# Reordering the stage borders of a two-block transformer kernel

## The chip, the cores and the metric

The kernel runs on one core of one Trainium2 chip. The metric is the time of one execution on the device in microseconds (us), the median of several runs. In the profile PE is TensorE's matmuls, PEld its weight loads, DVE is VectorE, ACT is ScalarE, POOL is GpSimd, and SP is SyncE, which here only issues DMAs.

## The reference

One sequence of 256 tokens of width 2048 in fp32 runs through two blocks. Only what the change touches is kept here.

```python
# first block: 2 layers of 16 heads of 128 (6 dilated with rotary, 6 neighbourhood, 4 memory)
mem_n = rms_norm(mem, mem_norm_g)
for l in range(2):
    z = rms_norm(x, norm_g[l]) @ w_in[l]        # q, k, v, gate of each head
    o = attention(heads of z, mem_n @ w_mem_kv[l])
    x = x + (o * silu(gate)) @ w_out[l]
x = rms_norm(x, final_g)
# second block
z = rms_norm(x, norm1_w) @ w_in                 # state-space input, q, k, v, two gates
dt = exp(log_step); mag = exp(lr * dt)          # 64 groups x 64 states
ab = mag * (cos(li * dt), sin(li * dt))         # and (ab - 1) / (lr + i li), small elementwise chains
y_ssm = scan(...); y = gelu(y); y_ssm = y * sigmoid(y @ w_glu + b_glu)
y_attn = diff_attention(q, k, v)                # 8 heads
m = sigmoid(gs) * (y_ssm @ w_proj_ssm) + sigmoid(ga) * (y_attn @ w_proj_attn)
x = x + m @ w_out
h = rms_norm(x, norm2_w); x = x + (silu(h @ w_gate) * (h @ w_up)) @ w_down
```

## The kernel before

Each engine has its own instruction list, written out by hand; semaphores join them. Nothing is scheduled at run time, so the order in each list is the order of the work on that engine.

All weights are streamed from HBM in chunks of 128 x 1024 (eight 128 x 128 tiles) into a ring of four buffers `w_raw`. A product keeps fp32 precision by splitting both operands: ACT writes the high part of a chunk (`split_hi`, L753; L745 for the first four chunks), DVE subtracts it from the raw chunk and writes the low part (`split_lo`, L1393; L1386 for the first four), and PE multiplies high by high, high by low and low by high. In a joined chunk (`chunk_joined`, L2191 and L2192) high and low part of x lie side by side, and each weight tile costs one matmul of 512 columns and one of 256; a plain chunk (`chunk`, L2179 to L2181) has three matmuls of 256 columns for each tile. Both wait for the chunk's low part (`w_lo_ready`), and set `w_free` when done, which lets SP load the buffer again and ACT split it. So PE, DVE and ACT pass each chunk along, and DVE's list also holds everything that empties PSUM (`evac`), the softmax, the norms and the rotary turns (`evac_rope`).

The first block works in periods, one a head (`head_period` on each engine, layer `l`, head `h`): eight chunks for q, k, v and the gate of this head, and between them on PE the scores (`attn_scores`), the transposes of the probabilities (`attn_turn`, L2225) and the values of the head before. Sixteen periods and then the output product (`out_block`) make a layer. The first period of a layer has the root of the norm as well: column sums on PE, `norm_root` on ACT (a logarithm, then an exponential, each with its table), `norm_tail` on DVE. The first memory head has a second norm of that kind. In layer 1 the tables of the state space are also built, a few tiles a period (`tile` on PE and ACT, `tile_turns` and `tile_lags` on DVE).

In layer 0 DVE also works out the parameters of the state space, in five chains of 10 to 19 instructions on 128 x 32 values, each of which waits for the one before: `step_sizes` (L1301 to L1316, 17 instructions), `turn_counts` (10), `magnitudes` (L1320 to L1328, 19), `input_terms` (10) and `input_factors` (13). They run in periods 1, 2 and 3 (counted from 0), through the argument `extra`: ahead of `split_lo(p, 2)` or ahead of `split_lo(p, 4)`. ACT evaluates two sines for them in period 2 (`turned`).

After the first block come the q, k, v products of the second (`head_2`, with `output_sums` for the norm of an earlier head's result), the gates (`gates`), the product inside the state space's output (P_GLU), the two projections (P_PROJ, `mix`), the output product and the feed-forward, which ends with `ffn_down`: DVE adds the product to `res` (L2083 and L2084), and SP stores four column blocks at a time.

```python
def split_lo(p, c, parts=(0, 1)):          # DVE; split_hi on ACT has the same order
    for s in parts:
        n = 2 * c + s
        dve.wait_ge(w_hi_ready, 8 * p + n + 1)
        dve.tensor_tensor(w_lo[:, n % RING, :], w_raw[:, n % RING, :],
                          w_hi[:, n % RING, :].bitcast(F32), ALU.subtract).then_inc(w_lo_ready, 1)
```

Of the kernel before, what the change touches and what calls it, by code (L numbers as in the profile page):

```python
# [14 lines left out]
P = 128  # L15
T = 256
NQ = T // P
D = 2048
# [53 lines left out]
def build(nc, ap, out):  # L72
    ctx = ExitStack()
    with ctx:
# [59 lines left out]
        zeros = part(1, 2, pair)  # L134
# [23 lines left out]
        ssm_t = mem_in.rearrange("p a b -> p (a b)").rearrange("p (a b) -> p a b", a=16)  # L158
# [249 lines left out]
        FIRST_SPLITS = {0: (0,), CH - 1: (1, 2), KT - 1: (3,)}  # L408
# [35 lines left out]
        def _(sp):  # L444
# [75 lines left out]
            for k in range(4):  # L520
                sp.wait_ge(down_used, 4 * (N_GROUPS - 1) + k + 1)
                sp.dma_start(out[:, 4 * k:4 * k + 4, :], res[:, 4 * k:4 * k + 4, :]).then_inc(out_stored, 16)
            sp.wait_ge(out_stored, 64)
# [3 lines left out]
        def _(pool):  # L527
# [3 lines left out]
            pool.memset(zeros[:], 0.0).then_inc(pad_zeroed, 1)  # L531
# [15 lines left out]
            pool.wait_ge(pad_zeroed, 2)  # L547
# [73 lines left out]
            pool.tensor_tensor(sq_sum[:], zeros[:], zeros[:], ALU.add).then_inc(sq_summed, 1)  # L621
# [114 lines left out]
        def _(act):  # L736
# [129 lines left out]
            def head_period(p, l, h, bias_src, norm=False, mem=None, mem_next=True, prev=True, prev2=True, last=False,  # L866
                            turned=False, den=False, mem_norm=False, ct=0, odd=False):
                g = l * HEADS + h
                first = norm and l == 0
                if not first:  # L870
                    split_hi(p, 1)
                if turned:
                    act.wait_ge(param_sums, 1)
                    act.activation(ssm_t2[:, 0, :], ssm_f[:, 0, :], ACT.Sin, scale=TURN)
                    act.activation(ssm_t2[:, 1, :], ssm_f[:, 0, :], ACT.Sin, scale=TURN / 2).then_inc(param_func, 1)
# [4 lines left out]
                split_hi(p, 2)  # L880
                if first:
                    x_squares(2)
                    x_squares(3)
                if mem_norm:
                    norm_root(NORM_AT[0] + 7, 2)
                if den:
                    act.wait_ge(den_ready, 1)
                    act.dma_start(t_vec[:], ap["t_vec"]).then_inc(t_vec_landed, 16)
                    act.dma_start(mem_in[:], ap["mem"][:, 0:2, :]).then_inc(mem_landed, 16)
# [4 lines left out]
                split_hi(p, 3)  # L894
                if first:
# [29 lines left out]
            x_squares(1)  # L925
            act.wait_ge(consts_landed, 7 * 16)

            for l in range(DEPTH):
# [9 lines left out]
                head_period(p0 + 1, l, 1, ap["dil_bias"], prev2=False, odd=True)  # L938
                if l == 0:
                    head_period(p0 + 2, l, 2, ap["dil_bias"], turned=True)  # L940
                    head_period(p0 + 3, l, 3, ap["dil_bias"])
                    head_period(p0 + 4, l, 4, ap["dil_bias"], mem=0, den=True)
# [41 lines left out]
                for c in range(1, 4):  # L984
                    split_hi(po, c + 1, (1,) if c == 1 else (0, 1))
# [105 lines left out]
            norm_root(N0 + 1, ROOT_AT[DEPTH] + 1)  # L1091
            norm_root(N0 + 9, ROOT_AT[DEPTH] + 2)
# [123 lines left out]
            for c in range(4):  # L1216
                split_hi(P_PROJ, c + 1, (1,) if c == 0 else (0, 1))
                mix_upper(c)
# [64 lines left out]
        def _(dve):  # L1283
# [248 lines left out]
            def head_period(p, l, h, kind, norm=False, mem=None, prev=True, prev2=True, extra=(None, None),  # L1532
                            mem_norm=False, last=False):
# [5 lines left out]
                if prev:  # L1539
# [19 lines left out]
                if norm:  # L1559
# [7 lines left out]
                    halves_sum(k_t[:], p, 1)  # L1567
                    norm_tail(rstd[:], NORM_AT[l])
# [4 lines left out]
                if norm and l == 0:  # L1573
                    split_lo(p, 4, (1,))
# [4 lines left out]
                else:  # L1579
                    evac(k_t[:] if kind == "mem" else q_t[:], p, 0, rstd_m[:] if kind == "mem" else rstd[:], l == 0)  # L1580
                if prev:
# [7 lines left out]
                if prev:  # L1589
# [7 lines left out]
                if extra[1] is not None:  # L1597
                    extra[1]()
                if l == 1:
                    tile_turns(2 * h + 1)  # L1600
                if not (norm and l == 0):
                    split_lo(p, 4)
                evac(q_t[:] if kind == "mem" else v_t[:], p, 2, rstd[:], True)
                if l == 1:
                    tile_lags(2 * h + 1, 1, last)

# [9 lines left out]
            for l in range(DEPTH):  # L1616
# [12 lines left out]
                with dve.Fori(4 if l == 0 else 2, N_DIL) as h:  # L1629
                    head_period(p0 + h, l, h, "dil", mem=h - 4 if l == 0 else None)  # L1630
                with dve.Fori(na0, m0) as h:
                    head_period(p0 + h, l, h, "na", mem=h - 4 if l == 0 else None)
# [21 lines left out]
                for c in range(1, 4):  # L1654
                    split_lo(po, c + 1, (1,) if c == 1 else (0, 1))
# [172 lines left out]
            rstd_of(p_ps[:, 0, :], rstd1, N0)  # L1828
            dve.wait_ge(norm_step, N0 + 6)
            dve.tensor_tensor(nt[:], rstd1, rstd1, ALU.mult).then_inc(norm_step, 1)  # L1830
            dve.wait_ge(norm_step, N0 + 7)
            dve.tensor_tensor(nt[:], nt[:], p_ps[:, 1, :], ALU.mult).then_inc(norm_step, 1)
            dve.wait_ge(norm_step, N0 + 8)
            dve.tensor_scalar(nv[:], nt[:], 1.0 / D, EPS, ALU.mult, ALU.add).then_inc(norm_step, 1)
            norm_tail(rstd[:], N0 + 8)
            dve.wait_ge(norm_step, N0 + 14)
            dve.tensor_tensor(rstd[:], rstd[:], rstd1, ALU.mult).then_inc(norm_step, 1)
            dve.wait_ge(norm_step, N0 + 15)
# [192 lines left out]
            for c in range(4):  # L2031
                split_lo(P_PROJ, c + 1, (1,) if c == 0 else (0, 1))
# [134 lines left out]
        def _(pe):  # L2167
# [106 lines left out]
            def first_jobs(p):  # L2274

                pe.wait_ge(z_free, 2)
                for s in range(2):
                    for c in range(2):
                        chunk_joined(z_ps[c], p, 2 * s + c, range(CH * s, CH * (s + 1)), x_both, s == 0, s == 1,
                            (lambda kt: pe.wait_ge(x_lo_ready, kt + 1)) if c == 0 else None).then_inc(w_free, 1)  # L2280
# [177 lines left out]

            def head_2(i, prev=True, prev2=True, sums=False):
# [11 lines left out]
                if prev2:  # L2471
                    output_sums(i)
                job2(p, 2, x_hi, x_lo, ring=4)
# [42 lines left out]
            def gates(p, j, first=False, attn=None):  # L2516
                for c in range(4):
                    job2(p, c, x_hi, x_lo)
                    if attn is not None:
# [3 lines left out]
                        if c == 1:  # L2523
                            if prev:
                                scores2(i, True)
                            output_sums(i)
# [308 lines left out]
```

## Time and profile before

| | |
|---|---|
| median of 3 runs | 2434.28 us (2433.3 to 2437.17) |
| profiled execution | 2435.06 us, span 2433.4 us |
| PE busy | 2404.1 us (99% of the span) |
| DVE busy | 1712.9 us (70%) |
| ACT busy | 1223.4 us (50%) |
| POOL busy | 527.3 us (22%) |
| mean granted clock of TensorE | 0.997 of full speed |
| DMA | 485.07 MB, 199 GB/s on the mean |

The span is the stretch of the profiled execution that holds all instructions; the 1.66 us between it and the execution's time lie around it. Times in the rows count from the start of the span. PE's busy time is a union: the end of a matmul is modelled and overlaps the next one's start, so that the gaps tell more than the share.

### The profile page before, as it was taken

What the parts mean: (1) busy time and instruction counts of PE and PEld (TensorE: products, weight loads), DVE (VectorE), ACT (ScalarE), POOL (GpSimd) and SP (SyncE); (2) the same over time, 40 slices, a digit from 0 to 9 for tenths busy, and PEclk for the clock granted to TensorE, in tenths of its full rate; (3) what the DMA queues carried; (4) which work ended last, traced back from release to release, by engine and by line L of the source; (5) the groups of instructions that cost most, each with busy time, mean ns of one, the idle gap of its engine ahead of it and who ended that gap; (6) DMA issues with size and microseconds to landing.
All of it is one profiled execution on the core that took longest, in us unless ns stands there. A gap on an engine that the chain in (4) does not pass through costs nothing.

```text
span 2433.4 us, 45170 instructions
## 1 busy us (share of the span) xinstructions
PE 2404.1 (99%) x15288; PEld 2173.7 (89%) x15288; DVE 1712.9 (70%) x2649; ACT 1223.4 (50%) x1838; POOL 527.3 (22%) x1003
## 2 busy tenths in 40 slices
PE   8999999999999999999999999999999999999999
PEld 7888888989999999999999999998888888888888
DVE  8977776668888887678888875666555555555555
ACT  5455454455666665566665444444444444444442
POOL 2310032246767773210011221111000000000000
PEclk9999999999999999999999999999999999999999
DMA  7765566656666665555557876766777677777774
GB/s 243 218 201 198 189 216 209 188 184 202 198 204 209 200 196 179 187 185 196 167 189 245 262 219 223 228 201 179 204 191 191 191 192 190 190 190 192 190 190 147
DMA packets 257100, 485.07 MB, mean 199 GB/s; under 512 B 23688, under 2 KB 171860, under 8 KB 256736
## 3 DMA queue, kind: packets, MB, share of 16 engines
q1 hardware_dynamic: 216064, 415.66, 56.2%
q10 hardware_dynamic: 29632, 35.30, 4.5%
q0 software_dynamic: 11296, 32.68, 4.4%
q8 instruction: 67, 1.10, 0.2%
q14 instruction: 41, 0.34, 0.0%
HBM read 455.20 MB, written 31.08 MB: 200 GB/s over the span
## 4 chain that ended last, share of the span: by engine, by line
PE 85%; DVE 8%; issue 3%; ACT 3%; DMA 0%; ACTq 0%; DVEq 0%; SPq 0%; POOL 0%; POOLq 0%
PE z_ps L2191 14%; PE z_ps L2179 9%; PE z_ps L2181 9%; PE z_ps L2180 9%; PE z_ps L2192 7%; PE z_ps L2590 7%; PE z_ps L2591 7%; PE z_ps L2596 7%; DVE w_lo L1393 3%; ACT w_hi L753 1%; PE o_ps L2234 1%; PE s_ps L2216 1%; PE p_ps L2626 1%; PE o_ps L2626 1%; PE v_ps L2626 1%
## 5 line engine op out<-in xcount | busy, mean ns | idle before, releaser
L1393 DVE TENSOR_TENSOR w_lo<-w_raw,w_hi 128x1024 fp32r<-128x1024 f32 x518 | 638.9, 1262 | 221.4 <-ACT w_hi L753 219.5
L753 ACT ACTIVATE w_hi<-w_raw 128x1024 fp32r<-128x1024 f32 x518 | 529.4, 1050 | 243.1 <-PE z_ps L2192 130.3
L2050 DVE TENSOR_TENSOR w_lo<-w_raw,w_hi 128x1024 fp32r<-128x1024 f32 x262 | 320.8, 1226 | 300.5 <-ACT w_hi L1233 300.2
L2191 PE MATMUL z_ps<-x_both,w_hi 128*128 128x512 f32 x1440 | 517.9, 402 | 6.7 <-DVE w_lo L1393 3.5
L1233 ACT ACTIVATE w_hi<-w_raw 128x1024 fp32r<-128x1024 f32 x262 | 277.9, 1061 | 415.3 <-PE z_ps L2596 267.8
L2179 PE MATMUL z_ps<-x_both,w_hi 128*128 128x256 f32 x1376 | 398.5, 290 | 7.2 <-DVE w_lo L1393 6.5
L2192 PE MATMUL z_ps<-x_both,w_lo 128*128 128x256 f32 x1440 | 404.1, 281 | 0.0
L2181 PE MATMUL z_ps<-x_both,w_lo 128*128 128x256 f32 x1376 | 390.5, 284 | 0.0
L2180 PE MATMUL z_ps<-x_both,w_hi 128*128 128x256 f32 x1376 | 390.4, 284 | 0.0
L2191 PEld LDWEIGHTS z_ps<-x_both,w_hi 128*128 128x128 f32 x1440 | 271.8, 189 | 70.5 <-issue 7.1
L2179 PEld LDWEIGHTS z_ps<-x_both,w_hi 128*128 128x128 f32 x1376 | 265.0, 193 | 11.8 <-issue 10.1
L2590 PE MATMUL z_ps<-w_hi,x_both 128*128 128x512 f32 x704 | 275.0, 391 | 0.0
L2591 PE MATMUL z_ps<-w_hi,x_both 128*128 128x512 f32 x704 | 274.1, 389 | 0.0
L2192 PEld LDWEIGHTS z_ps<-x_both,w_lo 128*128 128x128 f32 x1440 | 273.1, 190 | 0.6
L2180 PEld LDWEIGHTS z_ps<-x_both,w_hi 128*128 128x128 f32 x1376 | 265.2, 193 | 0.5
L2181 PEld LDWEIGHTS z_ps<-x_both,w_lo 128*128 128x128 f32 x1376 | 264.9, 193 | 0.0
L2179 PE MATMUL z_ps<-y_hi,w_hi 128*128 128x256 f32 x736 | 210.3, 286 | 1.9 <-DVE w_lo L1393 1.8
L2180 PE MATMUL z_ps<-y_lo,w_hi 128*128 128x256 f32 x736 | 208.2, 283 | 0.0
L2181 PE MATMUL z_ps<-y_hi,w_lo 128*128 128x256 f32 x736 | 208.2, 283 | 0.0
L2596 PE MATMUL z_ps<-w_lo,x_both 128*128 128x512 f32 x704 | 188.2, 389 | 0.0
L2596 PEld LDWEIGHTS z_ps<-w_lo,x_both 128*128 128x128 f32 x704 | 132.1, 188 | 27.5
L2591 PEld LDWEIGHTS z_ps<-w_hi,x_both 128*128 128x128 f32 x704 | 132.2, 188 | 27.2
(464 smaller groups left out, 4183.9 us busy)
## 6 DMA issues: line engine op xcount, KB each, us to landing
w_raw<-in_w SPq DMA_DIRECT2D x624, 512.0 KB, 4.3
w_raw<-in_w SPq DMA_DIRECT2D x160, 256.0 KB, 3.3
w_raw<-in_w SPq DMA_DIRECT2D x80, 384.0 KB, 4.9
w_raw<-in_w SPq DMA_DIRECT2D x80, 128.0 KB, 3.0
tab_d<-arena ACTq DMA_DIRECT2D x32, 256.0 KB, 2.9
res<-tab_d POOLq DMA_DIRECT2D x16, 384.0 KB, 5.6
arena<-tab_d POOLq DMA_DIRECT2D x16, 384.0 KB, 5.8
tab_d<-arena ACTq DMA_DIRECT2D x32, 128.0 KB, 2.5
```

Source lines behind the costliest of these rows:

```text
L753: act.activation(w_hi[:, n % RING, :], w_raw[:, n % RING, :], ACT.Copy).then_inc(w_hi_ready, 1)
L1233: act.activation(w_hi[:, k % RING, :], w_raw[:, k % RING, :], ACT.Copy).then_inc(w_hi_ready, 1)
L1393: dve.tensor_tensor(w_lo[:, n % RING, :], w_raw[:, n % RING, :], w_hi[:, n % RING, :].bitcast(F32), ALU.subtract).then_inc(w_lo_ready, 1)
L2050: dve.tensor_tensor(w_lo[:, k % RING, :], w_raw[:, k % RING, :], w_hi[:, k % RING, :].bitcast(F32), ALU.subtract).then_inc(w_lo_ready, 1)
L2179: pe.matmul(z, wh, hi[:, kt, :], start=(first and i == 0), stop=False)
L2180: pe.matmul(z, wh, lo[:, kt, :], start=False, stop=False)
L2181: m = pe.matmul(z, wl, hi[:, kt, :], start=False, stop=(last and i == len(kts) - 1))
L2191: pe.matmul(z[:], wh, both[:, :, kt, :], start=(first and kt == kts[0]), stop=False)
L2192: m = pe.matmul(z[:, 0, :], wl, both[:, 0, kt, :], start=False, stop=(last and kt == kts[-1]))
L2590: pe.matmul(z[t], x_hi[:, kt, r], hi_w[:, :, i * P:(i + 1) * P], start=(kt == 0), stop=False)
L2591: pe.matmul(z[t], x_lo[:, kt, r], hi_w[:, :, i * P:(i + 1) * P], start=False, stop=False)
L2596: m = pe.matmul(z[t], x_hi[:, kt, t * P:(t + 1) * P], lo_w[:, :, i * P:(i + 1) * P], start=False, stop=(kt == KT - 1))
```

## The change

In the head periods of layer 0 the five chains move from the middle of periods 1 to 3 to the end of periods 2 to 6, one each (`extra` is now one function, called last), behind the last `evac`. The sines move with them to period 4, and two DMAs that ACT issues move: the first memory rows into period 4 without a wait for the chains, `t_vec` into the first memory head's period. The scratch of the chains gets a buffer of its own (`ssm_work`), which was `zeros`.

In the second period of each layer (`second`) and in the first of layer 1 DVE's order changes: `split_lo` goes ahead of ropes, tile work and gate work. In the first memory head ACT does `norm_root` first. In the begin, chunk 0 is multiplied by all its high parts first and then by all its low parts, and one of ACT's squarings moves behind a split. In the second block the two norms of `head_2`'s first use are rooted together on tiles twice as wide, `output_sums` moves into the middle of a product, and `split_lo`/`split_hi` move ahead of `evac_gate`, `gate_out`, `out_block` and `mix`. The last bank is added and stored in two halves, so the output has five stores in place of four.

```diff
@@ ACT, DVE: the begin
-        FIRST_SPLITS = {0: (0,), CH - 1: (1, 2), KT - 1: (3,)}
+        FIRST_SPLITS = {2: (0,), CH - 1: (1, 2), KT - 1: (3,)}
@@ SP: the stores
-            for k in range(4):
+            for k, of in enumerate((slice(0, 4), slice(4, 8), slice(8, 12), slice(12, 14), slice(14, 16))):
@@ ACT head_period
                 if not first:
                     split_hi(p, 1)
-                if turned:
...
+                if mem_norm:
+                    norm_root(NORM_AT[0] + 7, 2)
                 if prev2:
                     y_upper(g - 2, h - 2)
+                if early_split:
+                    split_hi(p, 2)
...
                 split_hi(p, 3)
+                if turned:
+                    act.wait_ge(param_sums, 1)
+                    act.activation(ssm_t2[:, 0, :], ssm_f[:, 0, :], ACT.Sin, scale=TURN)
+                    act.activation(ssm_t2[:, 1, :], ssm_f[:, 0, :], ACT.Sin, scale=TURN / 2).then_inc(param_func, 1)
@@ ACT, DVE: output product of the first block, and the same at the projections
-                    split_hi(po, c + 1, (1,) if c == 1 else (0, 1))
+                    split_hi(po, c + 1, (1,))
+                    if c < 3:
+                        split_hi(po, c + 2, (0,))
                     out_block(po, c - 1, l, c - 1)
@@ ACT: both roots
-            norm_root(N0 + 1, ROOT_AT[DEPTH] + 1)
-            norm_root(N0 + 9, ROOT_AT[DEPTH] + 2)
+            act.wait_ge(norm_step, N0 + 3)
+            act.activation(ns2, nv2, ACT.Ln).then_inc(norm_log, 1)
+            act.wait_ge(norm_log, ROOT_AT[DEPTH] + 1)
+            act.activation(nr2, ns2, ACT.Exp, scale=-0.5).then_inc(norm_step, 1)
@@ ACT: before P_GLU
             split_hi(P_GLU, 1)
+            section(32)
+            split_hi(P_GLU, 2, (0,))
             gate_out(2 * KT - 1)
-            split_hi(P_GLU, 2, (0,))
-            section(32)
@@ DVE head_period
+                second = prev and not prev2
+                if second and l == 1:
+                    evac(gate_z[:], p - 1, 3, rstd[:], True)
                 if not (norm and l == 0):
                     split_lo(p, 1)
+                if second and l == 0:
+                    split_lo(p, 2)
...
-                if extra[0] is not None:
-                    extra[0]()
-                split_lo(p, 2)
+                if not (second and l == 0):
+                    split_lo(p, 2)
...
-                if norm and l == 0:
+                if norm and l == 1:
+                    split_lo(p, 4, (0,))
+                    tile_lags(1, 1)
+                if norm:
                     split_lo(p, 4, (1,))
...
-                if extra[1] is not None:
-                    extra[1]()
...
                 evac(q_t[:] if kind == "mem" else v_t[:], p, 2, rstd[:], True)
...
+                if extra is not None:
+                    extra()
@@ DVE: the periods of layer 0
-                head_period(p0 + 1, l, 1, "dil", prev2=False, extra=(step_sizes, turn_counts) if l == 0 else (None, None))
+                head_period(p0 + 1, l, 1, "dil", prev2=False)
                 if l == 0:
-                    head_period(p0 + 2, l, 2, "dil", extra=(magnitudes, input_terms))
+                    head_period(p0 + 2, l, 2, "dil", extra=step_sizes)
+                    head_period(p0 + 3, l, 3, "dil", extra=turn_counts)
+                    head_period(p0 + 4, l, 4, "dil", mem=0, extra=magnitudes)
                     constants()
-                    head_period(p0 + 3, l, 3, "dil", extra=(input_factors, None))
+                    head_period(p0 + 5, l, 5, "dil", mem=1, extra=input_terms)
+                    head_period(p0 + 6, l, 6, "na", mem=2, extra=input_factors)
@@ DVE gates, and before P_GLU
+                if j == 1:
+                    evac_gate(p - 1, 3, 4 * j - 1)
                 split_lo(p, 1)
-                if not first:
+                if j > 1:
                     evac_gate(p - 1, 3, 4 * j - 1)
...
-            split_lo(P_GLU, 1)
+            split_lo(P_GLU, 1, (0,))
             evac_gate(P_GLU - 1, 3, 2 * KT - 1)
+            split_lo(P_GLU, 1, (1,))
+            section(32)
             split_lo(P_GLU, 2, (0,))
-            section(32)
@@ DVE ffn_down
+                dve.wait_ge(w_free, RING + base + 2 * k + 1)
+                a = dve.tensor_tensor(res[:, 4 * k:4 * k + 2, :], d_ps[k % 2][0][:], res[:, 4 * k:4 * k + 2, :], ALU.add)
+                if k == 3:
+                    a.then_inc(down_used, 1)
                 dve.wait_ge(w_free, RING + base + 2 * k + 2)
-                dve.tensor_tensor(res[:, 4 * k:4 * k + 2, :], d_ps[k % 2][0][:], res[:, 4 * k:4 * k + 2, :], ALU.add)
@@ PE head_2 (and gates in the same way)
-                if prev2:
-                    output_sums(i)
-                job2(p, 2, x_hi, x_lo, ring=4)
+                job2_around(p, 2, i, prev2)      # output_sums between the two chunks of the job
```

## Rows read from the trace of the kernel before

**Rows 1.** Page, part 1: busy time and share of each engine

```profile
PE 2404.1 (99%) x15288; PEld 2173.7 (89%) x15288; DVE 1712.9 (70%) x2649; ACT 1223.4 (50%) x1838; POOL 527.3 (22%) x1003
```

**Rows 2.** Windows: stretch, length, busy PE, PEld, DVE, ACT, POOL; clock, DMA

```profile
0.00:41.00 41.00, 35.58 (x196) 30.61 (x196) 30.10 (x48) 27.22 (x39) 9.56 (x19) 1.00 0.77 264
41.00:95.00 54.00, 47.93 (x254) 40.99 (x254) 51.45 (x118) 23.49 (x35) 17.70 (x23) 0.94 0.66 198
330.00:345.00 15.00, 13.39 (x78) 11.50 (x77) 12.98 (x19) 7.43 (x11) 4.82 (x7) 1.00 0.69 218
535.00:570.00 35.00, 30.60 (x195) 28.45 (x195) 30.68 (x61) 20.98 (x40) 19.45 (x45) 0.90 0.57 185
960.00:975.00 15.00, 14.28 (x116) 14.00 (x115) 6.88 (x10) 7.11 (x12) 2.58 (x4) 1.00 0.36 109
1045.00:1070.00 25.00, 22.86 (x188) 22.58 (x187) 16.70 (x31) 16.97 (x24) 4.00 (x8) 1.00 0.46 155
1285.00:1530.00 245.00, 242.09 (x2032) 241.45 (x2031) 179.78 (x352) 109.28 (x152) 46.87 (x85) 1.00 0.73 235
1530.00:2424.00 894.00, 894.00 (x4487) 761.20 (x4486) 530.83 (x576) 378.04 (x413) 25.08 (x30) 1.00 0.69 192
```

**Rows 3.** Waits of PE, by line and what ended them: total, times, longest

```profile
PE p_ps L2225 <- DVE arena L1483: 5.0, 3, 2.7
PE z_ps L2179 <- DVE m_both L1927: 1.2, 1, 1.2
PE p_ps L2424 <- DVE arena L1739: 0.3, 1, 0.3
```

**Rows 4.** Timeline of the begin, POOL and DVE: start, duration, line

```profile
18.86 2.41 POOL L546 TENSOR_TENSOR arena<-arena 128x1024 f32<-128x1024 f32 x1 [15.82 <-ACT arena L916]
19.83 3.66 DVE L1393 TENSOR_TENSOR w_lo<-w_raw,w_hi 128x1024 fp32r<-128x1024 f32 x2 [1.54 <-ACT w_hi L753]
40.91 0.43 DVE L1425 TENSOR_TENSOR arena<-arena,rstd 128x256 f32<-128x256 f32 x1
```

**Rows 5.** DVE timeline: first and last instruction of `step_sizes`

```profile
45.67 0.17 DVE L1301 TENSOR_SCALAR arena<-arena 128x32 f32<-128x32 f32 x1
...
49.21 0.18 DVE L1316 TENSOR_SCALAR ssm_lam<-arena 128x32 f32<-128x32 f32 x1
```

**Rows 6.** DVE and PE timelines around the end of period 4

```profile
142.56 1.22 DVE L1393 TENSOR_TENSOR w_lo<-w_raw,w_hi 128x1024 fp32r<-128x1024 f32 x1
151.69 0.28 PE L2192 MATMUL z_ps<-x_both,w_lo 128*128 128x256 f32 x1
151.81 0.40 PE L2191 MATMUL z_ps<-x_both,w_hi 128*128 128x512 f32 x1
```

**Rows 7.** DVE and PE timelines at the begin of layer 1

```profile
541.76 0.43 DVE L1441 TENSOR_TENSOR arena<-arena 128x256 f32<-128x256 f32 x1
546.42 2.56 DVE L1393 TENSOR_TENSOR w_lo<-w_raw,w_hi 128x1024 fp32r<-128x1024 f32 x2
547.79 0.55 PE L2179 MATMUL z_ps<-x_both,w_hi 128*128 128x256 f32 x1 [4.40 <-DVE w_lo L1393]
```

**Rows 8.** DVE timeline of the second block's norm

```profile
1054.88 0.41 DVE L1412 TENSOR_SCALAR arena<-p_ps 128x256 f32<-128x256 f32 x1
1065.14 2.35 DVE L1393 TENSOR_TENSOR w_lo<-w_raw,w_hi 128x1024 fp32r<-128x1024 f32 x2
```

**Rows 9.** DVE timeline before the product inside the state space

```profile
1499.11 0.69 DVE L1995 TENSOR_TENSOR arena<-m_both 128x512 f32<-128x512 f32 x1 [5.49 <-DMA sg_d<-arena]
1500.44 1.22 DVE L1393 TENSOR_TENSOR w_lo<-w_raw,w_hi 128x1024 fp32r<-128x1024 f32 x1
```

**Rows 10.** The end: DVE timeline, and the stores among the DMA issues

```profile
2429.05 0.69 DVE L2083 TENSOR_TENSOR res<-p_ps,res 128x512 f32<-128x512 f32 x1 [4.14 <-PE o_ps L2657]
2429.66 0.68 DVE L2084 TENSOR_TENSOR res<-o_ps,res 128x512 f32<-128x512 f32 x1
out<-res SPq DMA_DIRECT2D x4, 512.0 KB, 2.6
```

More of the change, by code:

```diff
@@ L133, in build @@
         tile_at = top[0]
-        zeros = part(1, 2, pair)
+        ssm_work = part(1, 2, pair)
         mem_in = part(1, 2, pair)
@@ L519, in _ @@
                 down_chunk(N_GROUPS, k, k)
-            for k in range(4):
+            for k, of in enumerate((slice(0, 4), slice(4, 8), slice(8, 12), slice(12, 14), slice(14, 16))):
                 sp.wait_ge(down_used, 4 * (N_GROUPS - 1) + k + 1)
-                sp.dma_start(out[:, 4 * k:4 * k + 4, :], res[:, 4 * k:4 * k + 4, :]).then_inc(out_stored, 16)
-            sp.wait_ge(out_stored, 64)
+                sp.dma_start(out[:, of, :], res[:, of, :]).then_inc(out_stored, 16)
+            sp.wait_ge(out_stored, 80)
         @block.gpsimd
@@ L620, in _ @@
             pool.wait_ge(sums_ready, 1)
-            pool.tensor_tensor(sq_sum[:], zeros[:], zeros[:], ALU.add).then_inc(sq_summed, 1)
+            pool.memset(sq_sum[:], 0.0).then_inc(sq_summed, 1)
             for i in range(N_NA):
@@ L871, in head_period @@
                     split_hi(p, 1)
-                if turned:
-                    act.wait_ge(param_sums, 1)
-                    act.activation(ssm_t2[:, 0, :], ssm_f[:, 0, :], ACT.Sin, scale=TURN)
-                    act.activation(ssm_t2[:, 1, :], ssm_f[:, 0, :], ACT.Sin, scale=TURN / 2).then_inc(param_func, 1)
+                if mem_norm:
+                    norm_root(NORM_AT[0] + 7, 2)
                 if prev2:
                     y_upper(g - 2, h - 2)
+                if early_split:
+                    split_hi(p, 2)
                 if prev:
                     gate_tanh(p - 1, l, g - 1, prev and not prev2)
-                split_hi(p, 2)
                 if first:
+                    split_hi(p, 2, (0,))
+                    x_squares(1)
+                    split_hi(p, 2, (1,))
                     x_squares(2)
                     x_squares(3)
+                elif not early_split:
+                    split_hi(p, 2)
+                if turned:
+                    act.dma_start(mem_in[:], ap["mem"][:, 0:2, :]).then_inc(mem_landed, 16)
                 if mem_norm:
-                    norm_root(NORM_AT[0] + 7, 2)
-                if den:
                     act.wait_ge(den_ready, 1)
                     act.dma_start(t_vec[:], ap["t_vec"]).then_inc(t_vec_landed, 16)
-                    act.dma_start(mem_in[:], ap["mem"][:, 0:2, :]).then_inc(mem_landed, 16)
                 if norm and l == 1:
@@ L1530, in tile_lags, with head_period @@
                 m.then_inc(m_ready, 1)
-            def head_period(p, l, h, kind, norm=False, mem=None, prev=True, prev2=True, extra=(None, None),
+            def head_period(p, l, h, kind, norm=False, mem=None, prev=True, prev2=True, extra=None,
                             mem_norm=False, last=False):
                 g = l * HEADS + h
+                second = prev and not prev2
+                if second and l == 1:
+                    evac(gate_z[:], p - 1, 3, rstd[:], True)
                 if not (norm and l == 0):
                     split_lo(p, 1)
+                if second and l == 0:
+                    split_lo(p, 2)
                 if prev2:
                     gated(g - 2)
-                if prev:
+                if prev and not (second and l == 1):
                     evac(gate_z[:], p - 1, 3, rstd[:], True)
@@ L1580, in head_period @@
                     evac(k_t[:] if kind == "mem" else q_t[:], p, 0, rstd_m[:] if kind == "mem" else rstd[:], l == 0)
+                if second and l == 0:
+                    softmax_scale(g - 1)
                 if prev:
@@ L1588, in head_period @@
                         tile_lags(2 * h, 0, last)
-                if prev:
+                if prev and not (second and l == 0):
                     softmax_scale(g - 1)
@@ L1596, in head_period @@
                     mem_lower(mem)
-                if extra[1] is not None:
-                    extra[1]()
-                if l == 1:
-                    tile_turns(2 * h + 1)
-                if not (norm and l == 0):
+                if not norm:
+                    if l == 1:
+                        tile_turns(2 * h + 1)
                     split_lo(p, 4)
                 evac(q_t[:] if kind == "mem" else v_t[:], p, 2, rstd[:], True)
-                if l == 1:
+                if l == 1 and not norm:
                     tile_lags(2 * h + 1, 1, last)
+                if extra is not None:
+                    extra()
             for n in range(KT):
@@ L2031, in _ @@
             for c in range(4):
-                split_lo(P_PROJ, c + 1, (1,) if c == 0 else (0, 1))
+                split_lo(P_PROJ, c + 1, (1,))
+                if c < 3:
+                    split_lo(P_PROJ, c + 2, (0,))
                 if c == 0:
@@ L2276, in first_jobs @@
                 pe.wait_ge(z_free, 2)
+                wh, wl = ([w[:, 0, kt * P:(kt + 1) * P] for kt in range(CH)] for w in (w_hi, w_lo))
+                pe.wait_ge(w_hi_ready, 1)
+                for kt in range(CH):
+                    pe.wait_ge(x_lo_ready, kt + 1)
+                    pe.matmul(z_ps[0][:], wh[kt], x_both[:, :, kt, :], start=(kt == 0), stop=False)
+                pe.wait_ge(w_lo_ready, 1)
+                for kt in range(CH):
+                    m = pe.matmul(z_ps[0][:, 0, :], wl[kt], x_both[:, 0, kt, :], start=False, stop=False)
+                m.then_inc(w_free, 1)
                 for s in range(2):
                     for c in range(2):
-                        chunk_joined(z_ps[c], p, 2 * s + c, range(CH * s, CH * (s + 1)), x_both, s == 0, s == 1,
-                            (lambda kt: pe.wait_ge(x_lo_ready, kt + 1)) if c == 0 else None).then_inc(w_free, 1)
+                        if s + c > 0:
+                            chunk_joined(z_ps[c], p, 2 * s + c, range(CH * s, CH * (s + 1)), x_both, s == 0, s == 1,
+                                (lambda kt: pe.wait_ge(x_lo_ready, kt + 1)) if c == 0 else None).then_inc(w_free, 1)
             def head_period(p, l, h, kind, norm=False, prev=True, first=False, next_ct=None):
@@ L2457, in norm_sums, with job2_around @@
                 e.then_inc(qk_sums, 1)
+            def job2_around(p, c, i, prev2, ring=4):
+                pe.wait_ge(z_free, taken(p, c - ring))
+                for s in range(2):
+                    chunk(z_ps[c % ring][:, 0, :], p, 2 * c + s, range(CH * s, CH * (s + 1)), x_hi, x_lo, s == 0,
+                          s == 1).then_inc(w_free, 1)
+                    if s == 0 and prev2:
+                        output_sums(i)
             def head_2(i, prev=True, prev2=True, sums=False):
@@ L2517, in gates @@
                 for c in range(4):
-                    job2(p, c, x_hi, x_lo)
+                    if attn is not None and c == 2:
+                        job2_around(p, c, attn[0], True, ring=2)
+                    else:
+                        job2(p, c, x_hi, x_lo)
                     if attn is not None:
@@ L2522, in gates @@
                             values2(i)
[L2523 to L2526, printed above, removed]
+                        if c == 1 and prev:
+                            scores2(i, True)
                         if c == 3 and prev:
```

56 lines of the change are left out of this document (34 added, 22 removed).

## The prediction

> **What bounds the kernel now.** I read the page first, then busy time by windows, then PE's waits, then the timelines around each wait. The page says that PE is busy 99% of the span and DVE 70% [rows 1]: time can be won only where PE stands still or runs slowly. The windows say where that is. From 1530 to 2424 us PE is busy to the last hundredth [rows 2], so the feed-forward holds nothing. The gaps sit at the stage borders: 5.42 us in 0 to 41, 6.07 in 41 to 95, 1.61 in 330 to 345, 4.40 in 535 to 570, 0.72 in 960 to 975, 2.14 in 1045 to 1070, 2.91 in 1285 to 1530. Two of these stretches also show a granted clock under 1.00. The clock has two levels, 1.2 and 2.4 GHz, so a mean of 0.94 over 54 us is 6.5 us at the lower, which loses 3.2 us; 0.90 over 35 us is 7.0 us, which loses 3.5. In both stretches the clock fell after PE had idled. The list of PE's waits names DVE at nearly every border [rows 3]: the probabilities (L1483) and low parts of weights come late, not because DVE has too much to do but because something that PE doesn't need yet stands ahead in its list.
>
> A gap in these rows is a little smaller than the delay behind it: a matmul's row is 0.28 long and the next starts 0.12 after it [rows 6], so each gap hides 0.16 us.
>
> **The change part by part.**
>
> **The chains in layer 0.** `step_sizes` runs from 45.67 to 49.39 [rows 5], 17 instructions at 0.22 from start to start, just ahead of the low part for which PE then stands; `magnitudes` has 19, so 4.2 us, ahead of the softmax of period 2. These two are what makes the gaps of 41 to 95: without `step_sizes` the low part comes 3.7 us earlier, against a wait of about 2.5. Gaps and clock cost 6.07 + 3.2 = 9.3 there. I take 9.0, since a few tenths belong to other waits, and 7.5 as the low bound, where a second small wait stays.
>
> All five chains (69 instructions, 15.2 us by the same 0.22) now lie behind the last `evac` of periods 2 to 6. What hides them is DVE's lead. In period 4 the low part that follows that place ends at 143.78; its first matmul starts at 151.69 [rows 6] (the 43rd low part, the 43rd group of eight such matmuls). The lead is 7.9, and the longest chain takes 4.2, so 3.7 are left. DVE's load agrees: in 41 to 95 it is busy 51.45 of 54 [rows 2], but 12.4 of that are the four chains it holds (56 x 0.22), and only `step_sizes` comes back at its end: 42.8 of the 44.7 us to which PE's stretch would shrink, which fits with little to spare. Without the lead the chains would cost their full length; that is the rival on the other side. The sines move with their table loads to a place in ACT's list where ACT is half idle. The two DMA issues that move cost no engine time, and `t_vec` is wanted only in the output product, after several periods. The scratch buffer of its own removes a wait for the memory rows. All these I cost at nothing.
>
> **The first memory head.** `norm_root` goes ahead of the tanh work on ACT, so DVE's tail and the probabilities behind it come earlier. The gap of 1.61 goes: 1.6.
>
> **The begin of layer 1.** PE wants its next low part at 547.79 - 4.40 = 543.39 and gets the first half of the pair that starts at 546.42; before it stand two ropes and a tile's turns, from 541.76 on [rows 7]. The low part moves ahead of these, ends near 543.0, and PE doesn't stop there, so the clock doesn't fall either. That would be 4.40 + 3.5 = 7.9. But the ropes then come 1.2 later, and behind them wait the scores and the transposes. DVE is busy 30.68 of these 35 us, PE only 30.60 with 3.5 of them lost to the clock [rows 2], so DVE is the next bound, and the stretch can't shrink by more than DVE's idle 4.3. I take 4.3; the bounds are half of it (2.2), if DVE still idles between its waits, and 7.9, if its work can run over into later periods.
>
> **The borders of the output product, the gates and the projections.** Each moves a low part ahead of DVE work that isn't urgent. The gap in 960 to 975 goes (0.7). Of 2.91 in 1285 to 1530, 1.17 belong to P_GLU and 1.74 to the gates and the projections [rows 2, 3]; these 1.74 go.
>
> **P_GLU.** The section moves ahead, so the wait for `m_both` (1.2 [rows 3]) goes. In return `gate_out` comes behind a section and a split. Its store already holds DVE until 1499.11, and a low part waits behind that until 1500.44 [rows 9]. If the store comes about two of these low parts' times (2.1) later, the 1.17 turn into -0.9. I take 0.6, half the gain, since part of the store's delay is covered by DVE's idle 5.49.
>
> **Both roots at once.** From 1054.88 to 1065.14 DVE works at two roots one after the other [rows 8]. Joined, one round of ACT and one tail fall away, while each instruction is twice as wide; by the pieces in this stretch (0.41 for a 256-wide one, 0.69 for a 512-wide one) the low part comes about 3 us earlier against a gap of 2.14. The gap goes: 2.1.
>
> **`output_sums` in the middle of a job.** Same matmuls, later; at most the 0.3 of L2424 [rows 3] goes. I take 0.3, with 0 as the low bound.
>
> **The tail.** After the last matmul DVE adds two halves, 0.61 apart, and a store takes 2.6 to land [rows 10]. With the first half added and stored early, 0.6 goes at once, and the last store has half the bytes: between 0 and 1.3 less. I take 0.4 of it, nearer to nothing since no row shows a smaller store; 1.0 in all. The Trainium skill (DMA: Bandwidth & Descriptors, Anatomy of one DMA) gives, for DMAs that GpSimd issues, about 2.0 us each and 436 GB/s for the bytes; these are SP's. By it the half store would save an estimated 0.6, and the tail 1.2 in place of 1.0. It would also put the full store at 3.2, and the trace shows 2.6, so its fixed part looks too large here.
>
> **The begin.** A gap of 1.1 before the fifth chunk shrinks as the low part is split earlier. But PE then comes sooner to the scores, which wait for the `evac` that ends at 41.34 [rows 4], and this hangs on the norm's root, which nothing moves. I take 0, with 1.1 as the bound on the gain.
>
> **The sum.** 9.0 + 1.6 + 4.3 + 0.7 + 1.74 + 0.6 + 2.1 + 0.3 + 1.0 + 0 = 21.3. Eight gaps vanish whose delay is 0.16 longer than their row (the term of layer 1 is bounded by DVE and gets none): 1.3. In all 22.6. The span of 2433.4 becomes 2410.8 and the profiled execution's 2435.06 becomes 2412.5; the median of before is 0.78 below that execution, so I predict **2411.7 us**.
>
> **The rivals.**
>
> *DVE gives less.* DVE is the bound at the next place in layer 1 and at P_GLU: 2.2 in place of 4.3, -0.9 in place of 0.6, and 7.5 in place of 9.0. That is 5.1 less, 2416.8. For it speaks DVE's 51.45 of 54 and 30.68 of 35 [rows 2]. Chance 0.18.
>
> *More comes out.* Layer 1 gives 7.9, P_GLU 1.2, the begin 1.1: 5.3 more, 2406.4. Against it speaks DVE's load in layer 1. Chance 0.10.
>
> *POOL stops the chains.* A pair of low parts took 3.66 while an add of POOL ran to 21.27 [rows 4], where a pair alone takes 2.35 [rows 8]: 1.3 lost. If each of the five chains met such an add and had no lead left, that would be 6.6, 2418.3. Against it: 3.7 of lead remain behind the longest. Chance 0.04. This is the rule of the Trainium skill (SBUF — State Buffer, Who interferes with whom) that speaks against the change: a DVE instruction with two SBUF inputs and a GpSimd instruction share one port pair, and whoever starts first blocks the other until its end. By it a pair that starts at 19.83 loses what is left of the add, 1.44; the trace agrees with 1.3. By the rule alone, with no lead to cover it, the sum would be 16.0.
>
> *The reorder doesn't remove the waits behind which the clock falls.* Another wait takes the place of the removed one in 41 to 95 or in layer 1, and PE still runs at 1.2 GHz after it: 3.2 or 3.5 back and about as much idle time, 2418.5. Chance 0.04.
>
> *The other side: the chains stall PE in all five periods.* If DVE's lead at the end of periods 2 to 6 were nothing, PE would wait for all 15.2 us, and after each wait run at the lower clock as it does now after two waits (3.2, so 1.6 each): 15.2 + 8.0 = 23.2, more than the 22.6, so 2434.9, a little slower than before. It decides from a lead below the chains' 2.2 to 4.2. The 7.9 in period 4 speak against it, though period 2 is fuller. Chance 0.03.
>
> **How the numbers follow.** The forecast has 0.61 and by itself reaches from 2408.5 to 2415 (the terms of layer 0, layer 1 and P_GLU off by some 3 us together). Taking in the first two rivals, and most of those near 2418, gives 2406 to 2419, with under 2 in 10 outside. This kernel's runs tell 0.2%, 4.9 us, from no change. All cases but the last are faster by over 0.2%; of the last, most lies within 0.2%: faster 0.95, same 0.03, slower 0.02.
>
> **What the profile will show.** If the steps hold: no gap near 48 and 84, a granted clock of 1.00 in the windows that end near 90 and near 560, the rows L1301 to L1375's work at the ends of periods with no PE wait behind it; low parts of layer 1 ahead of the ropes and small waits of PE for L1425 and the scale; two table loads fewer at the second norm; five stores. A wait of PE for low parts within periods 2 to 6 would show the chains wrong; a clock under 1.00 near 550 would show layer 1 wrong; a late store before P_GLU its term.

## The result, and the profile after

The changed kernel takes 2421.03 us (median of 4 runs, 2416.31 to 2422.31), the kernel before 2434.99 in the same comparison; the ratio is 0.9939, interval 0.9925 to 0.9953. It is faster by 14.0 us where 22.6 were forecast, and it lies 2.0 above the range. The profiled execution took 2421.73 with a span of 2420.0.

The windows of the changed kernel, with the columns of [rows 2]:

```profile
0.00:41.00 41.00, 37.14 (x200) 31.29 (x201) 31.44 (x49) 29.05 (x41) 9.27 (x18) 1.00 0.76 266
41.00:95.00 54.00, 54.00 (x309) 47.11 (x308) 48.85 (x84) 22.30 (x35) 15.91 (x22) 1.00 0.75 231
120.00:140.00 20.00, 17.14 (x98) 14.74 (x98) 13.23 (x31) 11.23 (x17) 5.82 (x8) 1.00 0.57 177
140.00:160.00 20.00, 17.07 (x95) 14.59 (x94) 17.93 (x39) 9.95 (x18) 2.10 (x2) 0.96 0.54 176
160.00:180.00 20.00, 20.00 (x110) 17.46 (x109) 17.09 (x32) 8.11 (x14) 0.00 (x0) 0.95 0.56 179
530.00:560.00 30.00, 28.30 (x195) 25.78 (x195) 28.97 (x52) 19.27 (x35) 18.14 (x40) 1.00 0.59 189
```

From 41 to 95 PE has no gap at all, where it had 6.07, and the clock is 1.00. But between 120 and 160 there are two gaps of 2.9 that the kernel before didn't have, with the lower clock after the second. PE's list of waits names them: the first line below is DVE's scale, the second an activation that copies the probabilities.

```profile
PE p_ps L2267 <- DVE arena L1494: 4.3, 3, 2.9
PE o_ps L2276 <- ACT arena L857: 2.9, 1, 2.9
PE v_ps L2256 <- DVE arena L1436: 1.7, 2, 1.4
```

Both kernels have the same 15288 matmuls, so one trace can be laid on the other: the start of the n-th matmul after, less its start before, tells how far ahead the changed kernel is. Worked out from the two traces, at times of the kernel before:

| at (us of before) | ahead by | what lies between |
|---|---|---|
| 41 | 1.0 | the begin |
| 140 | 10.7 | layer 0, periods 1 to 3 |
| 170 | 2.6 | periods 4 and 5 |
| 345 | 3.9 | the first memory head |
| 535 | 3.5 | |
| 550 | 9.0 | begin of layer 1, the low part |
| 680 | 5.2 | layer 1, periods 1 to 5 |
| 975 | 6.1 | output product |
| 1075 | 8.3 | second norm |
| 1310 | 9.3 | `head_2`, gates |
| 1500 | 10.7 | P_GLU |
| 1530 | 12.1 | projections |
| end of span | 13.4 | the tail |

Two stretches give back what was won: 8.1 in periods 4 and 5, and 3.8 after the begin of layer 1.

What is late in period 4 stands in the timelines around 130 us. First the kernel before, then the changed one (POOL, ACT, DVE, PE):

```profile
129.63 0.58 POOL L574 DMA_DIRECT2D na_bias_d<-arena  x1 [0.30 <-POOL arena L572]
134.34 1.18 POOL L619 TENSOR_TENSOR arena<-arena 128x256 f32<-128x256 f32 x1 [4.13 <-ACT arena L826]
```

```profile
129.94 0.58 POOL L573 DMA_DIRECT2D na_bias_d<-arena  x1 [0.30 <-POOL arena L571]
132.61 0.73 POOL L618 TENSOR_TENSOR arena<-arena 128x256 f32<-128x256 f32 x1 [2.08 <-DMA na_bias_d<-arena]
...
124.85 0.40 ACT L825 ACTIVATE arena<-arena 128x256 f32<-128x256 f32 x1
...
133.37 0.42 ACT L825 ACTIVATE arena<-arena 128x256 f32<-128x256 f32 x1 [7.72 <-POOL arena L618]
...
134.77 2.36 DVE L1404 TENSOR_TENSOR w_lo<-w_raw,w_hi 128x1024 fp32r<-128x1024 f32 x2 [6.27 <-ACT w_hi L752]
...
136.22 1.13 PE L2276 MATMUL o_ps<-arena 128*128 128x256 f32 x4 [2.86 <-ACT arena L857]
...
158.36 1.07 PE L2267 MATMUL p_ps<-ident,arena 128*128 128x128 f32 x4 [2.93 <-DVE arena L1494]
```

POOL works through six rounds of `na_bias` (store, load, add, store, each step waiting for its own DMA) before it adds the squares of the memory rows (L619, now L618). Before, its last round landed at 132.6 and POOL then waited for ACT's first square. Now ACT is 9 us earlier, and its second square waits 7.72 for POOL to free the buffer `msq`. In ACT's list `split_hi(p, 4)`, for which DVE waits 6.27, stands behind that square, and behind it the copy of the probabilities (L857), for which PE stops. POOL's rounds didn't move (129.63 and 129.94 above): each waits for its own DMAs, and for nothing of PE's.

The tail, the merged norm and the stores went as described: the rows that answer to [rows 10] are

```profile
2414.11 0.69 DVE L2122 TENSOR_TENSOR res<-p_ps,res 128x512 f32<-128x512 f32 x1 [1.65 <-PE p_ps L2716]
2416.91 0.69 DVE L2126 TENSOR_TENSOR res<-o_ps,res 128x512 f32<-128x512 f32 x1 [2.11 <-PE o_ps L2716]
...
out<-res SPq DMA_DIRECT2D x3, 512.0 KB, 2.6
out<-res SPq DMA_DIRECT2D x2, 256.0 KB, 2.0
```

### The profile page after: what moved, and what is told of

Same layout as the page of the kernel before. It is cut to its first block, busy times and chain, and to the rows that moved or that the text cites. A ratio compares the mean times of both kernels' runs of the same rounds, so it can differ in the third digit from the quotient of the medians.

```text
span 2420.0 us, 45086 instructions
## 1 busy us (share of the span) xinstructions
PE 2400.7 (99%) x15288; PEld 2170.0 (90%) x15288; DVE 1714.1 (71%) x2644; ACT 1218.7 (50%) x1834; POOL 526.8 (22%) x1002
## 4 chain that ended last, share of the span: by engine, by line
PE 82%; DVE 7%; DMA 4%; issue 3%; ACT 2%; POOL 1%; ACTq 0%; DVEq 0%; SPq 0%; POOLq 0%
PE z_ps L2233 12%; PE z_ps L2221 9%; PE z_ps L2222 9%; PE z_ps L2223 9%; PE z_ps L2649 7%; PE z_ps L2650 7%; PE z_ps L2655 7%; PE z_ps L2234 6%; DVE w_lo L1404 3%; DMA arena<-na_pad_d 1%; ACT w_hi L752 1%; DMA na_pad_d<-na_one_d 1%; DMA na_bias_d<-arena 1%; PE o_ps L2276 1%; PE s_ps L2258 1%
```

## The experiments

**POOL's order.** Theory POOL: the stall of periods 4 and 5 is POOL's bias chain. Rival: the chains and sines that were moved into period 4 fill DVE and ACT.

```diff
-            for i in range(N_NA):
-                na_bias(i)
-            with pool.Fori(0, KT) as n:
+            def mem_sum(n):
                 pool.wait_ge(msq_ready, n + 1)
...
+            for i in range(N_NA - 1):
+                na_bias(i)
+            mem_sum(0)
+            mem_sum(1)
+            na_bias(N_NA - 1)
+            with pool.Fori(2, KT) as n:
+                mem_sum(n)
```

> The changed kernel, with POOL's first two memory sums moved ahead of its sixth bias round. Theory POOL: in the changed kernel PE reaches period 4 some 10 us earlier, but POOL's six bias rounds are paced by their own DMAs and end near 132 us as before, and the memory sum behind them holds ACT and so the low parts; with the sums ahead, the stalls of PE at 133 (3.0) and 155 (3.1, plus some 1.7 of half clock) go: about 8 less than the changed kernel, near 2413. Rival, chains: the sines on ACT and the 4.2 us of magnitudes on DVE fill period 4, and the order on POOL doesn't matter: near 2421, both stalls still there.

2415.58 (2414.92 to 2416.2), ratio 0.9916, interval 0.9903 to 0.9929, against 0.9939 for the changed kernel. Of both stalls 0.68 is left in its windows, and POOL's sum now follows ACT at once:

```profile
125.42 0.73 POOL L616 TENSOR_TENSOR arena<-arena 128x256 f32<-128x256 f32 x1 [10.08 <-issue]
...
120.00:140.00 20.00, 20.00 (x118) 17.63 (x117) 19.14 (x47) 11.35 (x16) 6.05 (x8) 1.00 0.61 174
140.00:160.00 20.00, 19.32 (x112) 16.70 (x111) 18.10 (x34) 11.83 (x19) 3.02 (x4) 1.00 0.65 212
```

At 200 us this kernel is 9.7 ahead of the kernel before, the changed kernel 2.6. The times differ by only 5.5, where 8 were expected: in its trace the stretch from 200 to 535 gives 1.2 more, and layer 1 (1.9) and P_GLU (0.9) give back 2.8 more (below).

**The magnitudes a period later.** `step_sizes` and `turn_counts` stay; `magnitudes`, `input_terms` and `input_factors` go behind periods 5, 6 and 7.

> The changed kernel, with the last three chains one period later (magnitudes behind period 5, not 4). Theory POOL: the first stall at 133 stays (3.0), since it is ACT's wait for POOL; the second, at 155, is the lead of DVE that the first has used up and magnitudes keeps from coming back, so it goes or shrinks to under 1: about 4 to 5 less, near 2416.5. Rival, chains: both stalls move to where the chain now is or go together: either 2421 or 2413.

2422.28 (2416.32 to 2424.23), no gain: the expected 2416.5 was missed. The second stall went, as the theory says, but the first was longer in this profile, because POOL came to its sum at 135.04 and not at 132.61, and the lower clock followed it (a granted clock of 0.91 in 120 to 140 and 0.92 in 140 to 160):

```profile
135.04 0.72 POOL L618 TENSOR_TENSOR arena<-arena 128x256 f32<-128x256 f32 x1 [2.08 <-DMA na_bias_d<-arena]
...
PE o_ps L2277 <- ACT arena L857: 5.8, 1, 5.8
```

POOL's end moved by 2.4 between these two executions, and why is not shown, so this run alone settles nothing; its second form, below, does.

**Layer 1's order undone**, in the changed kernel (DVE's `head_period` for `l == 1` as before):

> The changed kernel with DVE's order in the first two periods of layer 1 as before. The prediction put 4.3 on this border; the two traces show 5.4 won up to the transposes of period 1 and 3.8 given back until 680 us, 1.7 net. Theory, the table chain of POOL takes it back: 1.5 to 2 more than the changed kernel, near 2422.7. Rival, the loss after 560 has another cause than the earlier border: then undoing the border costs the full 4 to 5, near 2425.5.

2424.58 (2422.98 to 2425.72), 3.5 more, between the two. POOL came late in this profile too (a stall of 5.2 in period 4), so it was tried again without that stall, below.

**The control: POOL's order in the kernel before.**

> The kernel before, with POOL's first two memory sums ahead of its sixth bias round, nothing else changed. Theory POOL: before, PE is 10 us later in period 4 and POOL just in time, so nothing changes: 2434, within 2. Rival: POOL's place already costs time before, then 2 to 8 less.

2436.73, ratio 1.0005, interval 0.9996 to 1.0014. No change clear of noise, as the theory expects of a POOL that is just in time.

**One bias round more** ahead of the sums, in the changed kernel:

```diff
-            for i in range(N_NA):
+            for i in range(N_NA + 1):
                 na_bias(i)
...
-            for i in range(N_NA):
+            for i in range(1, N_NA):
                 na_bias(N_NA + i)
```

> The changed kernel with a seventh bias round of POOL (the first of layer 1's) ahead of the memory sums, the other direction of the first experiment. A round takes 16 to 17 us in the traces. Theory POOL: POOL's bias rounds set when period 4 can go on, so the stall there grows by a round: 2421 + 16 to 17, near 2437.5, later than the kernel before. Rival, the stall is DVE's or ACT's own: 2421.

2433.25 (2428.45 to 2436.87), 12.2 more: the direction as expected, the size short by 4, because this round took less time than the others (11.6). POOL's sum came at 145.36, which is 12.75 later than in the changed kernel, and PE's time follows it nearly one to one.

```profile
133.76 0.52 POOL L558 DMA_DIRECT2D na_pad_d<-na_one_d  x1 [2.06 <-DMA na_bias_d<-arena]
...
145.36 0.72 POOL L618 TENSOR_TENSOR arena<-arena 128x256 f32<-128x256 f32 x1 [2.09 <-DMA na_bias_d<-arena]
...
146.11 0.42 ACT L825 ACTIVATE arena<-arena 128x256 f32<-128x256 f32 x1 [21.20 <-POOL arena L618]
...
PE o_ps L2276 <- ACT arena L857: 16.4, 1, 16.4
```

**The magnitudes a period later, with POOL's new order:**

> POOL's sums ahead of its sixth bias round, and the last three chains one period later. Theory POOL: without POOL's hold the chain of 4.2 behind period 4 costs only the 0.85 by which PE waited at 151, so 0.5 to 1 less than 2415.6, near 2414.8. Rival, chains: if their place costs more, up to 3 less.

2414.3 (2413.88 to 2415.34), ratio 0.9912: 1.3 less than 2415.58. Their place in period 4 costs about 1 without POOL's hold; in the trace with the chains there, PE's lead falls by 0.9 between 150 and 170 us. This is the fastest of the kernels that do the whole computation, and faster than both kernels of the case.

**Layer 1's order undone, with POOL's new order:**

> POOL's sums ahead of its sixth bias round, as in the run that took the stall of periods 4 and 5 away (2415.6), and DVE's order in the first two periods of layer 1 as before. Theory, given back: what the border wins is lost again by 680 us to DVE's later waits and POOL's tiles, so undoing it costs 0 to 1.5: 2415.6 to 2417. Rival, the prediction's term: undoing it costs 4.3, near 2420.

2417.04 (2415.43 to 2419.22): 1.5 more, where the prediction's term was 4.3. The runs of the two kernels overlap (2414.92 to 2416.2 with the new order), and their two profiles don't show the 1.5: from 535 to 680 us the lead falls by 0.3 with the new order and grows by 0.8 with the old one. The new order is worth far less than 4.3 here, and how much is open.

**The chains back in the middle of periods 1 to 3**, with POOL's new order and the early low parts; the sines go back to period 2 with them:

```diff
+                if extra[0] is not None:
+                    extra[0]()
                 if not (second and l == 0):
                     split_lo(p, 2)
...
-                    head_period(p0 + 2, l, 2, "dil", extra=step_sizes)
+                    head_period(p0 + 2, l, 2, "dil", extra=(magnitudes, input_terms))
```

> POOL's sums ahead of its sixth bias round, the new order of the low parts kept, but the five chains back in the middle of periods 1 to 3. Theory, the chains' place is what made the stalls of layer 0: magnitudes stalls PE again in period 2 (2.9 and 1.2 of half clock) and step_sizes by up to the rest, 4 to 9 more than 2415.6: 2420 to 2425. Rival, the earlier low parts of period 1 do it alone: under 2 more.

2419.42 (2419.04 to 2421.91), 3.8 more, a little under what was expected. PE's waits for the scale come back (5.3 in 4 waits), and so does the lower clock:

```profile
PE p_ps L2275 <- DVE arena L1500: 5.3, 4, 2.3
...
41.00:95.00 54.00, 51.22 (x276) 44.13 (x276) 51.45 (x120) 21.94 (x33) 18.85 (x23) 0.94 0.68 213
```

From 41 to 95 us this trace wins 3.4, where the one with the chains at the ends of the periods wins 9.3. So the early low parts do part of it, and the chains' place the rest. The profiled execution (2421.91) is the slowest of the five, so the split by its trace is rough.

**The late part alone**, in the kernel before:

> The kernel before with the late part of the change alone: output product, second norm, output_sums, gates, the product inside the state space, projections, stores. By the trace of the changed kernel these give 0.95 + 2.4 + 0.1 + 0.84 + 1.42 + 1.35 + 1.3 = 8.4, so near 2426.9; by the prediction's terms 0.7 + 2.1 + 0.3 + 2.3 + 1.0 and 0.16 for each gap, 7.2, so near 2428. Rival: they hang on the earlier stages' order and give under 5.

2426.43 (2424.62 to 2427.64), ratio 0.9961: 9.1 less than the 2435.56 of this comparison. The late terms hold, and don't hang on the early ones.

**Thinned tiles.** In layer 1 PE also waits for POOL's tiles of the state space (L2299 from L597 and L598). Here the products with the imaginary part, and their sums, work on one column, so the tables are not the reference's.

```diff
-   pool.tensor_tensor(t, src, by_im.to_broadcast(list(src.shape)), ALU.mult).then_inc(xt_step, 1)
+   few = src[..., 0:1]
+   pool.tensor_tensor(t[..., 0:1], few, by_im.to_broadcast(list(few.shape)), ALU.mult).then_inc(xt_step, 1)
...
-   m = pool.tensor_tensor(dst[:, r], dst[:, r], t[:, 1 - r], op)
+   m = pool.tensor_tensor(dst[:, r, ..., 0:1], dst[:, r, ..., 0:1], t[:, 1 - r, ..., 0:1], op)
```

> POOL's sums ahead of its sixth bias round and the last three chains a period later (2414.3), and POOL's tiles of the state space thinned: three of each group of four instructions... two kinds of them, the products with the imaginary part and their sums, work on one column in place of all, so the tables are not the reference's. Theory, POOL's tiles take back what the border of layer 1 wins: PE's waits for the tiles in periods 1 to 4 of layer 1 (0.8, 0.3, 0.8, 1.1) go, 2 to 3 less, near 2411.8. Rival: they wait for DVE, ACT and the tables' store, then no change, 2414.

2411.05 (2408.95 to 2415.32): 3.3 less, and after period 1 no wait of PE's for the tiles over 0.2 is left before 690 us. But this run can't tell POOL's tiles from DVE: in the trace with whole tiles only 0.86 of PE's waits in 535 to 690 end with POOL, and the waits that end with DVE shrink too, by 1.7 in all. In the same stretch DVE's own low parts take less time. With whole tiles, then with thinned ones:

```profile
L1410 DVE TENSOR_TENSOR w_lo<-w_raw,w_hi 128x1024 fp32r<-128x1024 f32 x47 | 59.3, 1300 | 13.5 <-ACT w_hi L758 13.3
```

```profile
L1411 DVE TENSOR_TENSOR w_lo<-w_raw,w_hi 128x1024 fp32r<-128x1024 f32 x48 | 57.5, 1232 | 16.2 <-ACT w_hi L759 16.0
```

> The same thinned tiles, and DVE's order at the begin of layer 1 as before. Theory, POOL's tiles take back the border's gain: without that hold undoing the border costs 3 to 4.3 more than the thinned kernel. Rival, DVE's own later work takes it back: 0 to 1.5 more, as with whole tiles.

2413.34 (2412.14 to 2414.33): undoing the border costs 2.3 here, between both expectations, against 1.5 with whole tiles. With four runs each, whose ranges overlap, the two figures are not far apart. That POOL's tiles take a part of what the border wins is likely, but not shown: thinning them made DVE faster as well.

**The begin undone**, in the fastest kernel:

> POOL's sums ahead of its sixth bias round, the last three chains a period later, and the begin as before. The prediction put 0 on the begin; the traces with the new begin are 1.0 to 1.6 ahead at 41 us. Theory, the begin gives that much: 1.0 to 1.6 more, near 2415.6. Rival, the scores behind it take it back, as predicted: within 0.5 of 2414.3.

2416.55 (2415.26 to 2418.83): 2.25 more. In the traces its 41st us is 1.5 later, so the begin wins 1.5 there, and not 0. How much of it lasts is less sure: the two profiled executions have the same span, 2413.3, since the kernel with the new begin loses 1.4 between 200 and 320 us in its trace and this one 0.1.

## Why the prediction was wrong, point by point

**The step that failed** stands in the part on the chains: "What hides them is DVE's lead", with the 7.9 of period 4, and then "All these I cost at nothing". The lead was read at that time of the trace before, when POOL's bias rounds were over. With PE 10 us earlier the memory squares of period 4 meet the rounds, ACT waits 7.72, and the low parts of period 4 and the copy of the probabilities come late; 8.1 of the 10.7 won until then are lost by 170 us, and 0.9 with POOL's order mended. The prediction looked at POOL only as something that blocks a DVE instruction, never at where POOL's own list stands. POOL's order alone brings the changed kernel from 2421.03 to 2415.58, one round more puts it 12.2 back, and the same order does nothing in the kernel before: this is shown.

**Layer 0 until 95 us** was right: 9.4 won between 41 and 95 (term 9.0, and 0.16 for each gap), clock 1.00. With the chains back in the middle the trace wins 3.4 there, so that most of it is the chains' place, and the early low parts hold the rest, which the prediction didn't count.

**The begin of layer 1** was mis-sized: 4.3 forecast, 1.7 net in the changed kernel's trace, and 1.5, hardly clear of noise, when undone without POOL's stall. Up to 570 the size was good, 3.8: PE's next waits were the scores and the transposes, as forecast:

```profile
547.23 0.44 PE L2256 MATMUL v_ps<-ident,arena 128*128 128x128 f32 x2 [1.40 <-DVE arena L1436]
...
562.36 0.63 PE L2267 MATMUL p_ps<-ident,arena 128*128 128x128 f32 x4 [1.07 <-DVE arena L1494]
563.59 0.44 PE L2299 MATMUL z_ps<-ident,arena 128*128 128x128 f32 x2 [0.61 <-DVE arena L1454]
...
591.02 0.41 PE L2299 MATMUL z_ps<-ident,arena 128*128 128x128 f32 x2 [0.80 <-POOL arena L597]
```

But the prediction stopped at 570, and the next periods took another 2 us. In this trace three of PE's waits there end with POOL's tiles (0.8, 0.5, 0.5); the thinned tiles fit that, but don't separate it from DVE.

**The rival of the clock** came true in layer 1 of other runs. In the changed kernel and in the one with POOL's new order PE idles about as long in 550 to 570, for the same two waits. In the first the clock stays at 2.4 GHz, in the second it falls to 1.2 after them, and 0.91 over 20 us loses some 1.8, about what layer 1 gives back more there. What decides is not shown.

```profile
550.00:570.00 20.00, 18.33 (x123) 16.41 (x122) 19.31 (x40) 11.45 (x29) 10.15 (x24) 1.00 0.74 229
```

```profile
550.00:570.00 20.00, 18.06 (x109) 16.02 (x109) 17.55 (x36) 12.99 (x28) 14.58 (x34) 0.91 0.63 217
```

**The begin** was costed at 0 and gave 1.0 at 41 us in the changed kernel's trace and 1.5 in the experiment's. The scores at 41 us wait no longer than before; the root that was said to take the gain back came earlier with the rest.

**The late terms** were right, and mostly a little low: output product 0.96 (0.7), second norm 2.4 (2.1), gates 0.84 (0.6), projections 1.35 (1.1), with the 0.16 for each gap all within 0.2. P_GLU gave 1.4 (0.6): `gate_out`'s store wasn't late enough to matter in this trace. In most of the other runs with the new P_GLU 0.4 to 0.9 of it is lost again there. `output_sums` gave 0.1 at most (0.3). The memory head gave 1.3 (1.6). The tail gave 1.3 (1.0): the half store took 2.0 where the whole one takes 2.6, the 0.6 that the estimate from the Trainium skill gave (DMA: Bandwidth & Descriptors, Anatomy of one DMA), and not the 0.4 that I took.

**The rival on the other side** was wrong: with POOL's order mended, DVE's lead carries all five chains, and what is lost is about 1 us. **The rival of the shared port** doesn't decide in layer 0: the stalls go with POOL's order although its adds stay. In layer 1, where POOL works on its tiles, DVE's low parts are faster beside thinned ones (1232 ns for 1300), so there it may have a share; that stays open.

**The sum.** Of 22.6, periods 4 and 5 took 8.1, some 7.2 of it through POOL's rounds, and layer 1 some 2.6; the begin and P_GLU gave 1.8 more than their terms, and the rest cancels: 13.4 in the span.

## What to carry to other kernels

When a change makes the bounding engine earlier, go through every other engine's list for work whose pace that engine doesn't set (a chain of DMAs that wait for each other, a table built on GpSimd), and ask how long it was idle before the place where the lists meet. POOL had 1.8 us in hand (132.6 to 134.34) for a change that was to win 10; that row was in the trace before. A border's gain is then followed until the lead over the kernel before stays constant, not to the next wait alone.

## What the runs showed of the hardware

A bias round of POOL, made of DMAs that wait for each other, takes 14.2 to 18.8 us from issue to issue in the changed kernel, and its last round 15.1 until the sum (117.47 to 132.61), while the weights stream (DMA 202 GB/s in 117 to 133). In the run with one round more the last took 11.6 (133.76 to 145.36, above): PE stood still, no weights were streamed, and the DMA moved 69 GB/s in 134 to 145. That the stream is what lengthens a round fits this one round; no run tests it alone. In the changed kernel a whole round goes from one of these issues to the next:

```profile
100.68 0.52 POOL L558 DMA_DIRECT2D na_pad_d<-na_one_d  x1 [3.69 <-DMA na_bias_d<-arena]
...
117.47 0.53 POOL L558 DMA_DIRECT2D na_pad_d<-na_one_d  x1 [2.72 <-DMA na_bias_d<-arena]
```

A store of 256 KB takes 2.0 us and one of 512 KB 2.6 at the end of the changed kernel, so half the bytes save 0.6.
